# Output projection's first half over the retention and attention blocks, run during the mLSTM's sample step; GLA's gates and loads moved into that step

**Profile.** The page is one execution under the profiler, slowest core; times in us unless marked ns, Lnnn a source line. Parts: engine busy times, 40 slices in busy tenths (PEclk is TensorE's granted clock), DMA queues, the critical chain, the costliest instruction groups (busy, mean ns, idle before and its releaser), DMA issues.

```text
span 3076.6 us, 55545 instructions
## 1 busy us (share of the span) xinstructions
PE 2697.1 (88%) x21122; PEld 2597.1 (84%) x21122; DVE 1318.2 (43%) x2594; ACT 932.2 (30%) x1705; POOL 1095.0 (36%) x829
## 2 busy tenths in 40 slices
PE   3999799899988596999979997999898966979996
PEld 3999789878987596999979996898698966879995
DVE  4059657504353653132231793663244544422223
ACT  3222143212333331233332223332223424313331
POOL 2434233544421322443433342247333231224331
PEclk9999999999999688999989998999999987989998
DMA  3434433563723414333334344237544242333332
GB/s 137 116 106 115 144 84 87 167 191 100 223 65 98 143 47 127 85 80 82 79 105 120 102 111 143 76 96 217 156 133 152 79 120 101 77 112 83 83 81 81
DMA packets 174526, 346.41 MB, mean 113 GB/s; under 512 B 20776, under 2 KB 33880, under 8 KB 168824
## 3 DMA queue, kind: packets, MB, share of 16 engines
q1 hardware_dynamic: 150200, 285.44, 33.4%
q10 hardware_dynamic: 17856, 33.02, 2.9%
q0 software_dynamic: 6272, 25.17, 2.5%
HBM read 294.42 MB, written 49.14 MB: 112 GB/s over the span
## 4 chain that ended last, share of the span: by engine, by line
PE 59%; DVE 21%; DMA 7%; issue 4%; DVEq 4%; ACT 2%; SPq 2%; POOL 1%; ACTq 0%; POOLq 0%
PE gp L1031 45%; DMA raw<-in_w_in 3%; DVE sl L1864 3%; DVE sl L1862 3%; DVE sl L1865 2%; DVE gcs L1942 2%; DVEq L1941 1%; PE pCD L1247 1%; PE pCD L1222 1%; PE pCD L1430 1%; PE pAB L1430 1%; PE pCD L1372 1%; DVE sl L1620 1%; PE pCD L1117 1%; PE pCD L1329 1%
## 5 line engine op out<-in xcount | busy, mean ns | idle before, releaser
L659 POOL TENSOR_TENSOR wl<-raw,wh 128x512 fp32r<-128x512 f32 x752 | 1019.5, 1362 | 1836.9 <-ACT wh L725 1644.7
L1031 PE MATMUL gp<-xh,wh 128*128 128x260 f32 x6016 | 1268.1, 293 | 191.5 <-POOL wl L659 85.9
L1031 PE MATMUL gp<-xh,wl 128*128 128x260 f32 x6016 | 1232.5, 287 | 0.0
L1031 PE MATMUL gp<-xl,wh 128*128 128x260 f32 x6016 | 1231.6, 287 | 0.0
L1031 PEld LDWEIGHTS gp<-xh,wh 128*128 128x128 f32 x6016 | 954.7, 194 | 215.9 <-issue 110.1
L1031 PEld LDWEIGHTS gp<-xh,wl 128*128 128x128 f32 x6016 | 949.5, 193 | 0.0
L1031 PEld LDWEIGHTS gp<-xl,wh 128*128 128x128 f32 x6016 | 949.2, 193 | 0.0
L725 ACT ACTIVATE wh<-raw 128x512 fp32r<-128x512 f32 x752 | 467.1, 629 | 1328.6 <-PE gp L1031 1147.1
L2072 DVE TENSOR_TENSOR h<-h,gp 128x520 f32 (+1 forms) x32 | 22.3, 696 | 160.6 <-PE gp L1031 160.6
L2091 DVE TENSOR_TENSOR ub<-pAB,ub 128x520 f32<-128x520 f32 x16 | 11.2, 699 | 176.6 <-ACT ub L1006 176.6
L1862 DVE MAX8 sl<-sl 40x8 f32<-40x1025 f32 x64 | 78.1, 1221 | 19.6 <-DMA sl<-tmp_scores 9.5
(11 more groups left out here) (362 smaller groups left out, 2280.9 us busy)
## 6 DMA issues: line engine op xcount, KB each, us to landing
raw<-in_w_in SPq DMA_DIRECT2D x496, 256.0 KB, 3.0
raw<-in_w_out SPq DMA_DIRECT2D x128, 256.0 KB, 2.9
raw<-in_w_gate SPq DMA_DIRECT2D x128, 256.0 KB, 2.9
out_u<-ub ACTq DMA_DIRECT2D x124, 260.0 KB, 2.1
sl<-out_u SPq DMA_DIRECT2D x28, 1040.0 KB, 7.9
sl<-tmp_usr SPq DMA_DIRECT2D x24, 256.0 KB, 7.8
h<-in_x SPq DMA_DIRECT2D x4, 1040.0 KB, 8.6
tmp_mix<-sl SPq DMA_DIRECT2D x4, 1040.0 KB, 4.5
```

The costliest lines, as they stand in the source:

```text
L659: pool.tensor_tensor(wl[s][:, :, :], raw[s][:, :, :], wh[s][:, :, :].bitcast(F32), ALU.subtract)\
L1031: last = pe.matmul(gp[q][:, j, 0:HALF], w[s][:, k, :], x[:, k0 + k, j, :], start=(start and k == 0 and w is wh and x is xh), stop=(stop an ...
```

**Timings so far.**

| | us |
|---|---|
| median of 3 runs (3057.68 to 3074.93) | 3066.61 |
| the profiled execution | 3078.44 |
| its span on the core | 3076.6 |
| PE busy in it | 2697.1 (88%) |
| DVE busy | 1318.2 (43%) |
| ACT busy | 932.2 (30%) |
| POOL busy | 1095.0 (36%) |

**Reference program.**

```python
c = split_cols(rmsnorm(h, g_norm) @ w_in)
a_o = attend(...)                               # A: sparse attention over chosen keys
r_o, ret_s = retention(r_q, r_k, r_v, ret_s)    # R: chunks of 128, fixed decay
m_o, m_c, m_n, m_m = mlstm(m_q, m_k, m_v, i_pre, log_f, m_c, m_n, m_m)   # M
log_a = log_sigmoid(c['g_lr'] @ wg2 + bg2) / 16
g_o, gla_s = gla(g_q * DK**-0.5, g_k, g_v, log_a, gla_s)                 # G
mixed = concatenate([a_out * silu(a_z), r_out * silu(r_z),
                     m_out * silu(m_z), g_out * silu(g_z)])
h = h + mixed @ w_out
h = h + sigmoid(h @ ple_gw) * (pl @ ple_w)
```

**Change tried.** The first pass of `w_out` takes rows 0 to 3 (R) and 8 to 11 (A), which are through before the mLSTM; the mLSTM's rows 4 to 7 go to the second pass, with GLA's. So the first pass can begin in the mLSTM's sample step. ACT works `cuts.upto("in end")`, the last `w_in` tile, the rows of `g_v` and the 8 splits ahead of its wait for the sample rows. DVE's splits stand behind its own wait for these rows and the state. GLA's logits, log-sigmoid and first decays run between the sample step's wide operations, and so do the adds of the first tiles (`G.during0` to `G.during4`). The slots change: results R and A in slots 1 and 5, GLA's inputs q/k in 1, v in 2, z in 4, its state in 0, loaded early. `PLAN` moves 11 steps of `w_in` ahead into the mLSTM and leaves 12 steps for GLA's sample step, where there were 24 and 10 behind it. The `w_gate` tiles take their rows in the order 0, 8, 4, 12.

The table and the blocks:

```diff
+OUT_ROWS = ((0, 2 * KQ), (KQ, 3 * KQ))
+GATE_ROWS = (0, 2 * KQ, KQ, 3 * KQ)
-PLAN += [("Rs.state", 38), ("Rs.normed", 2), ("M.tiles", 0), ("M.load", 28), ("M.conv", 16), ("M.kq", 16)]
+PLAN += [("Rs.state", 38), ("Rs.normed", 2), ("M.tiles", 0), ("M.load", 28), ("M.conv", 16), ("M.kq", 20)]
-    PLAN += [(f"M{_c}.in", 3), (f"M{_c}.more", 6), (f"M{_c}.out", 13), (f"M{_c}.z", 2 if _c < 3 else 0)]
-PLAN += [("Ms.num", 30), ("Ms.normed", 0), ("in end", KQ * IN_ITEMS), ("G.logit", 16), ("G.ready", 14)]
+    PLAN += [(f"M{_c}.in", 3), (f"M{_c}.more", 6), (f"M{_c}.out", 14), (f"M{_c}.z", 3 if _c < 3 else 0)]
+PLAN += [("in end", KQ * IN_ITEMS)] + [(f"G.during{_i}", 6) for _i in range(6)] + [("Ms.num", 2), ("G.normed", 4), ("G.ready", 6)]
-PLAN += [("Gs.state", 24), ("Gs.normed", 0), ("out end", 0)]
+PLAN += [("Gs.state", 128), ("Gs.normed", 0), ("out end", 0)]
...
-        out_blocks = [(4 + k, slot[3][:, k]) for k in range(4)] + [(k, slot[4][:, k]) for k in range(4)] + \
-                     [(8 + k, slot[5][:, k]) for k in range(4)]
-        out_rest = [(12 + k, slot[2][:, k]) for k in range(4)]
+        out_blocks = [(k, slot[1][:, k]) for k in range(4)] + [(8 + k, slot[5][:, k]) for k in range(4)]
+        out_mlstm = [(4 + k, slot[3][:, k]) for k in range(4)]
+        out_rest = [(12 + k, slot[4][:, k]) for k in range(4)]
```

SP, in the mLSTM's sample step and in GLA:

```diff
+                sp.wait_ge(dve_done, dve_at.at(L, "Ms.y"))
+                sp.dma_start(flat(4), ins["s_c"][L]).then_inc(mlstm_c_landed, 16)
+                sp.wait_ge(mix_stored, 16 * MIXES * (L + 1))
+                sp.dma_start(wide(1), mix[:, 0:4]).then_inc(mix_landed, 16)
                 sp.wait_ge(act_done, act_at.at(L, "Ms.kq"))
...
+                sp.dma_start(wide(5), mix[:, 4:8]).then_inc(mix_landed, 16)
...
-                sp.wait_ge(dve_done, dve_at.at(L, "M3.gated"))
-                sp.dma_start(flat(4), ins["s_c"][L]).then_inc(mlstm_c_landed, 16)
+                ahead.upto("in end")
...
+                sp.wait_ge(dve_done, dve_at.at(L, "out.low"))
+                sp.dma_start(wide(1), u_tiles(L, "g_q", 4)).then_inc(gla_landed, 16)
                 ahead.upto("Ms.num")
                 sp.wait_ge(dve_done, dve_at.at(L, "Ms.num"))
+                sp.dma_start(wide(2), u_tiles(L, "g_v", 4)).then_inc(gla_v_landed, 16)
                 sp.dma_start(outs["c_s"][L], flat(4)).then_inc(mlstm_sample_stored, 16)
                 sp.dma_start(outs["n_s"][L], n32).then_inc(mlstm_sample_stored, 16)
...
+                sp.dma_start(flat(0), ins["s_gla"][L]).then_inc(gla_state_landed, 16)
+                ahead.upto("G.ready")
                 sp.wait_ge(mlstm_sample_stored, 16 * 3 * (L + 1))
...
+                sp.dma_start(wide(4), u_tiles(L, "g_z", 4)).then_inc(gla_z_landed, 16)
+                ahead.upto("G0.in")
+                sp.wait_ge(dve_done, dve_at.at(L, "out.low1"))
+                rows_of_v(L, gla_state_landed, "g_v", 3)
                 ahead.upto("G3.out")
                 sp.wait_ge(dve_done, dve_at.at(L, "G3.gated"))
-                sp.dma_start(flat(4), ins["s_gla"][L]).then_inc(gla_state_landed, 16)
-                rows_of_v(L, gla_state_landed, "g_v", 5)
```

ACT and DVE at GLA's head:

```diff
             def gla(L):
-                act.wait_ge(gla_landed, 16 * 3 * (L + 1))
-                act.activation(slot[2], slot[2], ACT.Silu)
...
+                act.wait_ge(dve_done, dve_at.at(L, "Ms.gated"))
+                for k, src in out_mlstm:
+                    high(L, "out", k, src)
                 cuts.upto("G.ready")
+                act.wait_ge(gla_z_landed, 16 * (L + 1))
+                act.activation(slot[4], slot[4], ACT.Silu).then_inc(act_done, act_at.step("G.silu"))
...
-                scans(0)
+                dve.wait_ge(gla_landed, 16 * (L + 1))
                 scaled(0)
                 adds.upto("G.ready")
+                low(L, "out", out_mlstm, "out.low1")
+                dve.wait_ge(act_done, act_at.at(L, "G.silu"))
+                gain(slot[4], "gg")
+                dve.wait_ge(mlstm_sample_stored, 16 * 3 * (L + 1))
+                dve.memset(att[:, :], 0.0)
+                dve.drain()
                 for c in range(NCH):
```

PE, in the mLSTM's sample step:

```diff
-                tiles.upto("Ms.num")
-                pe.wait_ge(dve_done, dve_at.at(L, "Ms.num"))
...
+                tiles.upto("in end")
+                pe.wait_ge(act_done, act_at.at(L, "Ms.kq"))
+                for q in range(2):
+                    pe.wait_ge(emptied[q], L * EMPTIED + (ROWS["g_z"] // P) // 2 + 1)
+                rows(L, 7)
+                pe.wait_ge(act_done, act_at.at(L, "rows7"))
                 for k, bank in enumerate((pA, pB)):
...
                 pe.wait_ge(dve_done, dve_at.at(L, "out.low"))
-                tiles.upto("G.logit")
+                tiles.upto("Ms.num")
+                pe.wait_ge(dve_done, dve_at.at(L, "Ms.num"))
+                pe.transpose(pB[0:H * B, 0:DV], kn[:, 0:H * B], ident).then_inc(pe_done, pe_at.step("Ms.rows"))
+                tiles.upto("G.normed")
+                turn_heads(L, "Ms", 1, H * B)
```

More of the change, by code:

```diff
@@ L100 @@
 for _name, _n in PLAN:
-    _at = min(_at + _n, KQ * (IN_ITEMS + (OUT_ITEMS if _name[0] == "G" else 0))) if _name != "out end" else 0
+    _at = min(_at + _n, KQ * (IN_ITEMS + (OUT_ITEMS if _name[0] == "G" or _name == "Ms.num" else 0))) if _name != "out end" else 0
     _at = max(_at, KQ * DUE.get(_name, 0))
@@ L633, in _ @@
                     for s in range(SLOTS):
-                        weights(s, t + (use + TO // 2), ins["w_gate"][t + L * TO, :, KQ * s:KQ * s + KQ])
+                        weights(s, t + (use + TO // 2), ins["w_gate"][t + L * TO, :, GATE_ROWS[s]:GATE_ROWS[s] + KQ])
                 if L < DEPTH - 1:
@@ L822, in mlstm @@
                 act.wait_ge(mlstm_rows_landed, 16 * 8 * (L + 1))
                 act.activation(o32, o32, ACT.Sigmoid).then_inc(act_done, act_at.step("Ms.sig"))
+                act.wait_ge(dve_done, dve_at.at(L, "G.abs"))
+                act.activation(soft2, soft2, ACT.Exp, scale=-1.0).then_inc(act_done, act_at.step("G.e"))
+                act.wait_ge(act_done, act_at.at(L, "G.e"))
+                act.activation(soft2, soft2, ACT.Ln, bias=1.0).then_inc(act_done, act_at.step("G.log"))
+                cuts.upto("G.during2")
@@ new lines, in decays @@
+            def decays(L, c):
+                b = lambda k, n=C: tA[:, k * C:k * C + n]
+                act.wait_ge(dve_done, dve_at.at(L, f"G{c}.bq"))
+                act.activation(tB[:, 256:512], tB[:, 0:256], ACT.Exp)
+                act.activation(tA[:, 256:512], tA[:, 0:256], ACT.Exp)
+                for i in range(C // GSUB):
+                    w = GSUB * (i + 1)
+                    for k in range(2):
+                        mid = k * C + GSUB * i + GSUB // 2 - 1
+                        act.activation(ke[:, KE[i] + k * w:KE[i] + k * w + w], b(k, w), ACT.Exp, bias=tA[:, mid:mid + 1], scale=-1.0)
+                for k in range(2):
+                    last = act.activation(ke[:, KE[4] + k * C:KE[4] + k * C + C], b(k), ACT.Exp, bias=tA[:, k * C + C - 1:k * C + C],
+                                          scale=-1.0)
+                last.then_inc(act_done, act_at.step(f"G{c}.exp"))
@@ L966, in _ @@
                 mlstm(L)
-                cuts.upto("in end")
-                store_u(L, 1, TI // 2 - 1, TI - 1)
-                rows(L, 7)
-                for s in range(SLOTS):
-                    act.wait_ge(consumed[s], L * TILES + TI + 1)
-                act.wait_ge(dve_done, dve_at.at(L, "Ms.gated"))
-                for i, (k, src) in enumerate(out_blocks):
-                    if i == 4:
-                        act.wait_ge(mix_landed, 16 * MIXES * (L + 1))
-                    high(L, "out", k, src)
                 gla(L)
@@ L1056, in item @@
                         pe.wait_ge(emptied[q], free)
-                    blocks(q, s, use, KQ * k, k == 0, k == (SLOTS - 1 if within_in else 1), a, b)
+                    blocks(q, s, use, KQ * k if within_in else OUT_ROWS[0][k], k == 0, k == (SLOTS - 1 if within_in else 1), a, b)
                 return item
@@ L1413, in _ @@
                 pe.wait_ge(dve_done, dve_at.at(L, "Ms.gated"))
-                tiles.upto("in end")
-                rows(L, 7)
                 gla(L)
@@ L1704, in mlstm @@
                 dve.wait_ge(mlstm_c_landed, 16 * 1 * (L + 1))
+                t, soft = decay, soft2
+                low(L, "out", out_blocks, "out.low")
+                dve.wait_ge(pe_done, pe_at.at(L, "G.logit"))
+                dve.drain()
+                for k, bank in enumerate((pA, pB)):
+                    dve.tensor_scalar(t[:, k, :, 0:TH], bank[:, :].rearrange("p (j t) -> p j t", j=2), pr("bg", k, k + 1), None, ALU.add)
+                    dve.tensor_scalar(t[:, k, :, TH:HALF], pC[:, B * k:B * k + B].rearrange("p (j b) -> p j b", j=2), pr("bg", k, k + 1),
+                                      None, ALU.add)
+                dve.drain()
```

(7 more changed lines are left out.)

173 lines of the change are left out of this document (80 added, 93 removed).

**Forecast.** PE, the busiest engine, loses time standing still or at 1.2 GHz; gains of 22.1 + 17.9 - 2.3 + 7 = 44.7 us a layer, doubled 89.4, took 3078.4 to 2989.0, less 11.8 for the median: 2977, range 2942 to 3024.

**Outcome.** The kernel now needs 2.4% less time.

| | before | changed |
|---|---|---|
| median, first set (4 runs each), us | 3065.02 | 2994.07 |
| a second set (9 and 5 runs) | 3073.29 | 2995.01 |
| the profiled execution | 3078.44 | 2991.91 |
| PE busy in it | 2697.1 | 2678.1 |

The ratio is 0.9762 (95% interval 0.9740 to 0.9785), in the second set 0.9739 (0.9722 to 0.9756): 71 to 78 us faster. The forecast was 2977, the range 2942 to 3024. Between the two profiled executions 86.5 us lie, where the sum of the prediction had 89.4.

What follows compares the result with a forecast made beforehand.

Steps and rivals of the forecast that it cites:

- joint, idle: Between w_in's end and the first pass of w_out: PE idle 11.0 us a layer until DVE's low splits end.
- sample step, PE for the add: mLSTM's sample step: PE idles 4.0 us a layer until tile 1's add frees the third tile's area.
- head, PE for the masks: GLA's head: PE idles 10 us a layer behind g_z's load, silu, gain and G0's masks, a new wait.
- GLA's sample step, idle: PE idle 6.9 us a layer there where it was 24.8, state and rows being loaded early: gain 17.9.
- clock (gain on L1045): PE's main matmul line in the three stretches: less time lost to 1.2 GHz, gain 7 us a layer, bounds 0 and 14.
- Item 250: Late w_in weight load at the joint: issued at +13.6 us from Ms.kq, landing at +22, between +16.6 and +26.
- The cause is one engine back: ACT stands at its sigmoid.: First stretch: PE's 14.3 us wait for POOL's cut comes from ACT's 15.7 us wait for sample rows, and goes.
- Rival A: DVE becomes the sample step's bound, POOL's cuts holding up its operations: 16 us a layer added, 3010 us, chance .18.
- The 8 us that I worked out from full blocking: Sample step: POOL cuts only between DVE's operations, 4 us a layer more idle, 8 in all, left out of the sum.
- The mLSTM's chunks: M1 and M3 have two cuts' less lead, -2.9 us a layer; four more steps at M.kq cover the copies' 1.8.
- Rival B: Weights land in time, by +14.4 us: the joint idles 2.6 instead of 11, 15.4 a layer gained, 2946 us, chance .12.
- Rival C: Transfers pile up at the joint and around g_z: at 142 GB/s 28.5 us a layer more, 3034; at 100 GB/s 3095; chance .15.

Runs made afterwards that it cites:

- before_again: The kernel before, unchanged, profiled a second time: 3063.6 us in 8 runs, the profiled execution's span 3061.6.
- early_item_free_low: Changed kernel, weight loads to item 250 issued ahead of the kq broadcasts, DVE's low splits not waiting for the sample rows: 2979.2 us, ratio 0.9709.
- before_late_sigmoid: Kernel before, with ACT's wait for the sample rows and the sigmoid moved behind the cuts up to Ms.num: 3060.6 us, ratio 0.9988.
- old_plan_m: Changed kernel with the mLSTM's table numbers as before, so 11 steps of w_in a layer stay for the sample step: 2994.5 us, ratio 0.9737.
- late_silu: Changed kernel with silu of GLA's z behind chunk G0's copies and decays, and the gain just ahead of G0's gating: 2976.25 us, ratio 0.9690.
- best_c: Changed kernel, early item 250, free low splits, late silu and gain, old mLSTM table, POOL's cuts held until GLA's sample state: 2951.7 us, ratio 0.9614.
- late_state: Changed kernel with GLA's state and rows of v loaded after the last chunk, as before: 3012.75 us, ratio 0.9813.

**Why the prediction was right, and where its steps were not.**

The time fell within the range and on the side that was forecast; 17 us are missing against 2977. Between medians the change brought 71 to 78 us, where the sum over the parts had 89.4: it was 11 to 18 too large. That the two first profiles lie 86.5 apart, within 3 of the sum, is luck. `before_again` shows why: the profile from which I took the rows was 15.0 longer than the second one, all of it in the two stretches that the change works on. Against the second profile the changed kernel's execution is 71.5 shorter (3061.6 and 2990.1), and the stretches give 35 and 33 us a layer where I had 45.8 (44.7 with the mLSTM's chunks). So I credited the change with time that this one execution lost there. I knew that it lay 11.8 above the median, took these off the end, and left the parts as they were; that put the forecast at 2977 and not at 2989.

Point by point, a layer, predicted and measured:

| term | predicted | measured |
|---|---|---|
| joint, idle | 11.0 | 14.4 |
| sample step, PE for the add | 4.0 | 1.9 |
| `Ms.num` behind `out.low` | 28 | 28.4 |
| g_z lands / silu done / gain done / masks done, behind `Ms.gated` | 15.2 / 17.1 / 19.8 / 21.4 | 16.0 / 17.9 / 19.6 / 21.4 |
| head, PE for the masks | 10 | 9.3 (11.4 in layer 2) |
| GLA's sample step, idle | 6.9 | 9.6 |
| chunks of GLA, idle | 3.4 | 2.8 |
| clock (gain on L1045), by the first profile of before | 7 | 8.4 (7.4 in layer 2) |
| the same, by the second | | 5.2 (2.4 in layer 2) |

- *The clock* is the term that came out by luck. By the first profile L1031 lost 21.3 to the lower level, and L1045 loses 118.05 less 105.2 at full speed, 12.8. By the second profile it lost 18.0 and 14.7, and the gain is 3.8 on average, half of what I took. PE's other work in the stretch, moreover, took 42.0 us in the changed kernel and 39.8 before.
- *The joint.* Item 250 landed at +25.4, inside my bounds (16.6 to 26) but not at the +22 I took. Its issue was late, at +17.4 instead of +13.6: SP's last sample load ahead of the gates' rows took 2.4 us to issue, and the gates' rows themselves went out at +16.2. It then took 8.0 to land. In `early_item_free_low` it lands 7 us earlier by its place in SP's order. The Trainium skill ("DMA: Bandwidth & Descriptors", Two DMAs through the same engine are not ordered) has descriptors within a queue start in order; the trace does not speak against it, with a load that lands 8.0 us after its issue behind the broadcasts and 2.9 in the median, but it doesn't show the order either: issued ahead of the broadcasts the load took 10.9.
- *"The cause is one engine back: ACT stands at its sigmoid."* This reading of the earlier trace rows was incomplete, and what followed from it failed: that ACT's cuts no longer behind the sample rows make the 14.3 go. `before_late_sigmoid` takes that wait away, and the time stays: behind it stood a wait for the next weight load, issued behind the broadcasts. The 14.3 did go in the changed kernel, for a cause that the prediction doesn't name: the last `w_in` loads are issued ahead of the broadcasts, because 11 steps were moved into the mLSTM. In `old_plan_m`, which has the changed kernel's ACT order and the old numbers, an 11.0 of the same kind is back. That the term came out was luck.
- *The sample step on DVE* came out as the sum had it. Rival A, DVE as the bound through POOL's cuts, did not show there: the wide operations took 2.26 to 2.60 us, and PE waited 1.9.
- *GLA's head* was right in each link, but one price was misread. The 2.70 of the earlier trace rows was not taken with POOL at rest; a cut runs beside it:

```profile
856.26 1.37 POOL L659 TENSOR_TENSOR wl<-raw,wh 128x512 fp32r<-128x512 f32 x1 [11.07 <-ACT wh L725]
```

  With POOL at rest in the changed kernel the gain took 1.69. The load of z landed .8 later than I had it, and the two nearly cancel. `late_silu` shows that this chain alone was worth 15 to 19 us.
- *GLA's sample step.* Another mis-sized term: I priced DVE's work there at 8.2, the time of rows taken with POOL at rest, and it took 11.0, since the second pass's cuts now fall into it. PE waited 3.3 instead of .4. `best_c` shows the cause: the cuts held, it takes 8.2 again and PE waits .5. By the Trainium skill ("SBUF - State Buffer", Who interferes with whom) DVE operations with two SBUF inputs contend with GpSimd reading SBUF; the trace agrees here (3.59 for 2.50, 3.45 for 2.36). The 8 us that I worked out from full blocking for the sample step before it did not come: PE waits for no cut there.
- *The mLSTM's chunks* were predicted 1.1 slower a layer; the stretch from 700 us to `Ms.kq` is 7.8 longer for 7.9 of work more, so nothing. The wait for cuts did grow as forecast (8.9 to 11.7, where I had 2.9 more), and that for the copies shrank by .9.
- Rival B (weights in time) fell with item 250 at +25.4. Rival C (transfers pile up): the head's stretch moved 188 GB/s, above the 142 that C set as the most; the kq broadcasts landed in 11.8 and z in 8.0, as in the kernel before (12.1 and 7.9). What there was of C is item 250's 8.0 us behind the broadcasts.
- Of the signs, PE's idle time in the first and last stretch was to be about 32 a layer and came at 35.6, 3.3 more.

Left open: how much of the gain belongs to the output's rows alone, since no kernel without the new pass 1 had all of the moved loads; and the 5 us of GLA's sample step that `late_state` leaves; and also what made the first execution of before slower in just those two stretches.

**What to carry to other kernels.**

A wait in program order can hide the one behind it. Before a stall is put down to the instruction that stands, look at what the next instructions on that engine would have waited for, here a weight load that SP issued behind two broadcasts; one run that takes the first wait away tells. A load that many steps hang on is issued ahead of large transfers, and a buffer's transformation (here silu and gain) stands just ahead of its first use, not at the head of a stage. An operation's duration is to be taken from a row with the same neighbour on POOL, and before rows of one profile are made into a forecast, a second profile of the same kernel tells which stretches differ between executions.
